# Engine orders of a chunked two-group decoder trunk rewritten: query sums, solver masks and block transfers

## The edit

The sums of squared queries and their product on GpSimd move from the even to the odd step, and so does the masking of V. In the even step og_turn has no sum ahead of it, the KK products and both decay rows come earlier, and go runs ahead of the second convolution. GpSimd normalises the gated group ahead of the solver. The first join on TensorE (l16) and the ones after it come one filler later. In the odd step the x transpose and og_turn move ahead of the ZG projection. The scratch tensor wd gets rows with a zeroed surround, filled once at the start, so that the solver's blocks come back in two transfers of 256-byte rows in place of 16 transfers of 64-byte rows; the two stores into it now write 64-byte rows in place of 1 KB rows. The lists of ScalarE and VectorE follow these orders.

```diff
     if it % 2 == 0:
         a = (("PJ0", pre1), ("PJ1", pre1), ("Z", tok), ("CV0", pre1), ("PJ2", pre1), ("CV1", pre1),
              ("PJ3", pre1), ("VG", tok), ("XT", turn), ("ZG", tok), ("OP0", main), ("OP1", main))
-        tb = (("CUM", pre1), ("KHT", main), ("QSUM", pre1), ("OGT", main))
...
         a = (("PJ0", keys), ("PJ1", keys), ("CV0", keys), ("Z", tok), ("CV1", keys), ("PJ2", pre2), ("PJ3", pre2),
-             ("GR", keys), ("VG", tok), ("CV2", pre2), ("ZG", tok), ("CV3", pre2), ("GT", keys), ("XT", turn),
+             ("GR", keys), ("VG", tok), ("CV2", pre2), ("CV3", pre2), ("XT", turn), ("ZG", tok), ("GT", keys),
              ("OP0", main), ("OP1", main))
-        tb = (("KTR", pre2), ("KHT", main), ("KSUM", keys), ("OGT", main), ("VTR", pre2))
+        tb = (("KTR", pre2), ("QSUM", pre2), ("KHT", main), ("KSUM", keys), ("OGT", main), ("VTR", pre2))
...
     vd_d = nc.dram_tensor("vd", [8, 8, 16 * 128 + 16], F32, kind="Internal").ap()
-    wd_d = nc.dram_tensor("wd", [2, 8, 8, 16, 16], F32, kind="Internal").ap()
+    wd_d = nc.dram_tensor("wd", [2, 64, 16 * 64 + 16], F32, kind="Internal").ap()
...
+        def xy_rows(half):
+            return XY16[64 * half:64 * half + 64].rearrange("p x c h j -> p (x c h) j")
+
+        def wd_rows(half):
+
+            return bass.AP(wd_d.tensor, 4 * 1040 * half, [[64, 64], [8 * 1040, 16], [1, 64]])
...
+            for half in range(2):
+                e.dma_start(out=wd_rows(half), in_=xy_rows(half)).then_inc(S["w_zero"], 16)
...
                     e.wait_ge(S["sol_ready"], b + 1)
-                    e.dma_start(out=wd_d[1].rearrange("c b j i -> (c b) (j i)"), in_=Wq[:]).then_inc(S["w_out"], 16)
-                    e.dma_start(out=wd_d[0].rearrange("c b j i -> (c b) (j i)"),
-                                in_=Xq[:].rearrange("q j i -> q (j i)")).then_inc(S["w_out"], 16)
+                    for x, src in ((1, Wq[:].rearrange("q (j i) -> q j i", j=16)), (0, Xq[:])):
+                        dst = bass.AP(wd_d.tensor, 64 * 1040 * x, [[1040, 64], [64, 16], [1, 16]])
+                        e.dma_start(out=dst, in_=src).then_inc(S["w_out"], 16)
                     e.wait_ge(S["w_out"], 32 * (b + 1))
-                    for m in range(8):
-                        for x in range(2):
-                            dst = XY16[16 * m:16 * m + 16, x, :, :, 16 * (m % 4):16 * (m % 4) + 16]
-                            e.dma_start(out=dst.rearrange("p c h j -> p (c h) j"),
-                                        in_=wd_d[x, :, m].rearrange("c j i -> j c i")).then_inc(S["xy_in"], 16)
+                    for half in range(2):
+                        e.dma_start(out=xy_rows(half), in_=wd_rows(half)).then_inc(S["xy_in"], 16)
...
                 e.wait_ge(S["ssqD_ready"], c + 1)
-                e.wait_ge(*emptied("tb", "QSUM", 2 * (c // 2) - 2))
+                e.wait_ge(*emptied("tb", "QSUM", 2 * (c // 2) - 1))
...
-                    if pre1:
-                        e.wait_ge(S["v_out"], 32 * (b + 1))
-                        for cc_ in range(2):
-                            ins = tt(V[:, cc_], V[:, cc_], mask16[:].unsqueeze(1).broadcast_to([128, 4, 128]), ALU.mult)
-                        ins.then_inc(S["vmask_ready"], 1)
+                    if main:
+                        norm_scale_G(c)
                     if pre1:
                         e.wait_ge(S["vq_in"], 16 * (b + 1))
                         stepped(e.tensor_copy(out=Wq[:, 1:240:34], in_=Vq[:, 1:240:34]))
                         join_pairs()
                         join(4)
-                        e.wait_ge(*a_read("CV1", it))
-                        e.wait_ge(*filled("tb", "KSUM", it - 1))
-                        tt(sqs[:], qT[:, b % 2], qT[:, b % 2], ALU.mult).then_inc(S["sqq_ready"], 1)
-                    if main:
-                        norm_scale_G(c)
-                    if pre1:
                         join(8)
                         e.tensor_copy(out=Xq[:], in_=q_ap(Wq, 256, 0, [[1, 16], [16, 16]])).then_inc(S["sol_ready"], 1)
                     if it == 14:
...
                         halo_out("PJ0", it)
+                    if pre2:
+                        e.wait_ge(S["v_out"], 32 * (b + 1))
+                        for cc_ in range(2):
+                            ins = tt(V[:, cc_], V[:, cc_], mask16[:].unsqueeze(1).broadcast_to([128, 4, 128]), ALU.mult)
+                        ins.then_inc(S["vmask_ready"], 1)
+                    if keys:
                         halo_out("PJ1", it)
                     row_scale(c - 1)
+                    if pre2:
+                        e.wait_ge(*a_read("CV1", it - 1))
+                        e.wait_ge(*filled("tb", "KSUM", it - 2))
+                        tt(sqs[:], qT[:, b % 2], qT[:, b % 2], ALU.mult).then_inc(S["sqq_ready"], 1)
                     if it == -1:
                         conv_weights(0, 2, 0)
                         conv_weights(0, 2, 1)
...
-                            e.wait_ge(*filled("tb", "QSUM", it - 1))
+                            e.wait_ge(*filled("tb", "QSUM", it))
                         tt(sqs[:], kT[:], kT[:], ALU.mult).then_inc(S["sqk_ready"], 1)
                     if pre2:
```

The list of TensorE:

```diff
+                    if pre1:
+                        decay_rows(it, 0)
+                        decay_rows(it, 1)
...
                         z_of(c)
                     if pre1:
-                        decay_rows(it, 0)
                         pj(it, 1, b, Q_, 256)
-                        decay_rows(it, 1)
...
+                    if pre1:
+                        cross(it, 0, "KK", lambda h: kT[:, h, 0:128])
+                        cross(it, 1, "KK", lambda h: kT[:, h, 128:256])
...
                     if pre1:
-                        cross(it, 0, "KK", lambda h: kT[:, h, 0:128])
-                        cross(it, 1, "KK", lambda h: kT[:, h, 128:256])
...
+                    if main:
+                        go(c)
+                    if pre1:
                         conv(it, 1)
                     if main:
                         kv(c)
-                        go(c)
...
-                    if pre1:
+                    if main:
...
+                        conv(it, 1)
+                    if pre2:
                         bank_free("tb", "QSUM", it)
                         e.wait_ge(S["sqq_ready"], b + 1)
                         for j in range(8):
                             ins = mm(TB[:, j:j + 1], sqs[:, j % 4, (j // 4) * 128:(j // 4 + 1) * 128], ones_bf[:])
                         ins.then_inc(S["tb_filled"], 1)
                     if main:
-                        og_turn(c)
-                    if tok:
-                        token_major("ZG", it, ZG_)
-                    if main:
...
-                        e.wait_ge(S["xy_in"], 256 * (b + 1))
+                        ga(c)
+                    if pre2:
+                        pj(it, 2, b, V_, 0)
+                        e.wait_ge(S["xy_in"], 32 * (b + 1))
                         e.wait_ge(S["vmask_ready"], b + 1)
                         l16_p(it)
                     if main:
-                        ga(c)
-                    if pre2:
-                        pj(it, 2, b, V_, 0)
+                        kv(c)
+                    if pre2:
+                        pj(it, 3, b, V_, 256)
                         l16_xy(it, 0)
                         l16_xy(it, 1)
-                    if main:
-                        kv(c)
-                    if pre2:
-                        pj(it, 3, b, V_, 256)
-                    if pre2:
-                        l32_p(it)
                     if keys:
                         if k == 0:
                             e.wait_ge(S["w8_ready"], 1)
@@ -1009,6 +1019,8 @@
...
                         go(c)
+                    if pre2:
+                        l32_p(it)
                     if tok:
                         token_major("VG", it, VG_)
...
                     if pre2:
                         l64_p(it)
+                        conv(it, 3)
+                        l64_y(it)
+                    if turn:
+                        turn_x(it)
+                    if main:
+                        og_turn(c)
                     if tok:
                         token_major("ZG", it, ZG_)
-                    if pre2:
-                        l64_y(it)
-                        conv(it, 3)
                     if keys:
...
                         ins.then_inc(a_sem("GT", it, "filled"), 1)
-                    if main:
-                        og_turn(c)
-                    if turn:
-                        turn_x(it)
                     if pre2:
                         w_of(it, 0)
-                        w_of(it, 1)
                     if main:
                         out_proj(it, 0)
                     if pre2:
...
+                    if pre2:
+                        w_of(it, 1)
                     if main:
                         out_proj(it, 1)
```

(120 more changed lines are left out.)

1 line of the change is left out of this document (removed).

## The computation

```python
# DEPTH 2, SEQ 2048, D_MODEL 1024; per layer one input projection of 3608 columns
dn_q, dn_k, dn_v, dn_z, dn_b, dn_a, g_q, g_k, g_v, g_z, g_r = split(x @ w_in)
dn_qkv = silu(causal_short_conv([dn_q, dn_k, dn_v], conv_w))      # 4 taps
q = l2norm(cq) * DN_DK ** -0.5; k = l2norm(ck)                    # 4 heads of 128
decay = where(causal, exp(G_i - G_j), 0)                          # chunks of 64
lower = eye + where(strict, (k*beta) @ k.T * decay, 0)
u, w = triangular_solve(lower, [v*beta, k*beta*exp(G)])           # unit lower triangle
attn = (q @ k.T) * decay
# scan over chunks: v_new = u - w S; o = (q exp(G)) S + attn v_new; S = S exp(G_last) + k_dec.T v_new
o_gla = gla_chunked(g_q, g_k, g_v, log_sigmoid(g_r @ w2 + b) / 16)
o = [rmsnorm(o_dn) * silu(dn_z), rmsnorm(o_gla) * silu(g_z)]
x = layer_norm(alpha * x + o @ w_out)
```

## The kernel as it stood

| | before |
|---|---|
| time, median of 3 runs | 1403.48 us (1397.03 to 1424.05) |
| the profiled execution's own time | 1399.07 us |
| its span on the slowest core | 1397.3 us |
| busy: PE / DVE / ACT / POOL | 1055.2 / 594.8 / 537.0 / 502.6 us |
| granted clock, core 1 (slowest) / core 7 (fastest) | 0.856 / 0.893 |
| chain that ended last | PE 44%, POOL 16%, DMA 12%, issue 9%, SPq 7%, ACT 6%, DVE 3% |
| from issue to landing, median | vd<-V 2.6, Vq<-vd 2.9, wd<-Wq 3.4, wd<-Xq 3.6, XY<-wd 1.9 us (x256) |

### Its profile

One profiled execution on the slowest core, in us unless ns is written; L12 is line 12 of the kernel. 1 busy time (PEld: TensorE's weight loads), 2 busy tenths in 40 slices (PEclk: granted clock), 3 DMA queues, 4 the chain that ended last, 5 costly groups with the idle time before them and its releaser, 6 DMA issues.

```text
span 1397.3 us, 34718 instructions; the slowest of 8 cores (1368.2 to 1397.3 us)
## 1 busy us (share of the span) xinstructions
PE 1055.2 (76%) x12240; PEld 754.3 (54%) x12240; DVE 594.8 (43%) x1210; ACT 537.0 (38%) x1459; POOL 502.6 (36%) x1051
## 2 busy tenths in 40 slices
PE   1637798897878889787675859868787879788674
PEld 1525575665656566565553646646565657566441
DVE  0111344545344453544443245444544455455454
ACT  1403435252443525343251533525353443535142
POOL 7350513415251341536243243241525242342411
PEclk9868887778988777899897889989998989989796
DMA  9952111201111120223637162120111111111110
GB/s 102 164 84 51 33 55 41 62 20 37 55 44 51 41 62 11 46 63 68 108 71 106 48 130 63 41 60 11 47 56 45 51 41 55 33 55 33 46 39 31
DMA packets 114149, 78.96 MB, mean 57 GB/s; under 512 B 64288, under 2 KB 101184, under 8 KB 113984
## 3 DMA queue, kind: packets, MB, share of 16 engines
q0 software_dynamic: 27552, 27.38, 14.3%
q1 hardware_dynamic: 86432, 49.37, 12.8%
HBM read 76.84 MB, written 27.26 MB: 75 GB/s over the span
## 4 chain that ended last, share of the span: by engine, by line
PE 44%; POOL 16%; DMA 12%; issue 9%; SPq 7%; ACT 6%; DVE 3%; POOLq 1%; ACTq 0%; DVEq 0%
PE A L657 28%; PE I L657 11%; POOL s L356 8%; SPq L349 6%; DMA wd<-Xq 3%; DMA XY<-wd 3%; DMA vd<-V 3%; DMA Vq<-vd 2%; POOL sqs L356 2%; POOL rs L356 2%; DMA convw<-conv_wt 2%; ACT L1063 2%; PE RA L657 1%; POOL V L356 1%; ACT og L1063 1%
## 5 line engine op out<-in xcount | busy, mean ns | idle before, releaser
L657 PE MATMUL A<-xT,w 128*128 128x256 bf16 (+1 forms) x2176 | 290.4, 292 | 41.2 <-DVE qhz L1260 23.7
L657 PEld LDWEIGHTS A<-xT,w 128*128 128x128 bf16 (+1 forms) x2176 | 217.4, 104 | 84.7 <-issue 46.8
L657 PE MATMUL A<-w,xT 128*128 128x512 bf16 x768 | 213.1, 428 | 30.3 <-DVE raw L1267 16.9
L657 PE MATMUL A<-w,oT 128*128 128x512 bf16 x512 | 147.5, 447 | 41.8 <-ACT gA L1063 37.2
L657 PEld LDWEIGHTS A<-w,xT 128*128 128x128 bf16 x768 | 78.4, 108 | 122.0 <-issue 77.3
L461 POOL CAST halo<-raw 128x6 fp32r<-128x6 f32 x96 | 18.0, 188 | 312.2 <-DVE raw L1267 182.0
L657 PE MATMUL A<-raw,dgw 128*128 128x256 f32 x768 | 120.8, 302 | 6.0 <-POOL dgw L356 2.7
L657 PEld LDWEIGHTS A<-w,oT 128*128 128x128 bf16 x512 | 55.5, 112 | 117.9 <-issue 86.0
L657 PEld LDWEIGHTS A<-raw,dgw 128*128 128x128 f32 x768 | 102.7, 199 | 11.8 <-issue 8.7
L1260 DVE SCALAR_TENSOR_TENSOR xr<-xr,A 128x512 f32<-128x512 f32 x64 | 43.9, 687 | 143.6 <-PE A L657 143.3
L1063 ACT ACTIVATE oT<-TB,gain 128x512 bf16<-128x512 bf16 x64 | 40.3, 681 | 115.2 <-PE TB L805 115.2
(11 more groups left out here) (183 smaller groups left out, 2214.3 us busy)
## 6 DMA issues: line engine op xcount, KB each, us to landing
xr<-x SPq DMA_DIRECT2D x32, 512.0 KB, 3.9
w<-w_in POOLq DMA_DIRECT2D x14, 1024.0 KB, 21.0
xa<-x POOLq DMA_DIRECT2D x32, 256.0 KB, 4.1
vd<-V SPq DMA_DIRECT2D x32, 256.0 KB, 2.6
x<-xr SPq DMA_DIRECT2D x16, 512.0 KB, 3.8
y<-xr SPq DMA_DIRECT2D x16, 512.0 KB, 3.3
w<-w_out POOLq DMA_DIRECT2D x4, 1024.0 KB, 24.7
XY<-wd SPq DMA_DIRECT2D x256, 8.0 KB, 1.9
```

What stands on the lines that cost most here:

```text
L657: return e.matmul(out, lhsT=lhsT, rhs=rhs, start=start, stop=stop)
```

## Measured

New time over old: 0.904, so faster.

The kernel with the change took 1266.06 us (median of 4, 1260.33 to 1271.78) against 1400.25 us for the kernel before (1397.03 and 1403.48); the ratio is 0.904 with a 95% interval of 0.896 to 0.912. In some executions one die shows a lower granted clock and the time is some per cent longer (1424.05 and 1427.60 us for the kernel before), and the times of kernels in this document are medians of the other executions, which the ratios use too. The profiled execution took 1260.33 us, with a span of 1258.5 us on core 1, the same core as before.

A forecast was written before the change was run, and what follows sets the result against it. TensorE was taken to bound the kernel: 206 - 24 - 16 - 24 = about 142 us less waiting, plus 16 us from the clock, gave some 1245 us, raised to 1260 us for missed waits; range 1205 to 1325 us.

The forecast's parts named there:

- Five waits of TensorE, 206 us within reach, to be added up.: Fixed stalls in each pair of steps, 230.8 us together; less 24.4 us in the pipeline's filling, 206 us were in reach.
- The net gain in waiting, put at 142 us,: On TensorE: 206 us in reach, less 24, 16 and 24 us of new or remaining waits, about 142 us.
- the new wait for the gated output: TensorE's wait showing behind the removed waits for sqs and qn: 1.5 us each, 24 us over 16 pairs.
- The wait for the blocks: TensorE's wait for the solver's blocks, with TensorE arriving about 8 us sooner: 1 us left per pair, 16 us.
- The other new waits: Other small waits of TensorE (P1, XY, OP0): 1.5 us, 24 us in total.
- The clock, put at 16 us,: Shorter idle of TensorE keeps some busy stretches at full speed: 1 us per pair, 16 us gained.
- the 15 us that the forecast had added for missed waits: Allowance for new waits missed in the rewritten lists, taking the estimate from some 1245 to 1260 us.
- The clock as a gain to be added: Clock of 0.66 around TensorE's stalls, 0.64 in a busy stretch; shorter idle was to add 16 us to the waiting gain.
- The way to the other side,: 64-byte stores and rows read back land late, each pair stands 10 us more for l16, about 1435 us; slower: 0.04.

## Looking back

### Why the prediction came true in its time and not in its steps

The forecast was 1260 us, and the kernel took 1266.06 us. The direction, the places and the time came out; the model behind the sum, by which the waits of TensorE add up, did not, nor did the size of its waiting term.

- **The main cause.** The kernel repeats one pair of steps. In it a way leads from the key products (KK) through the solver (store and read back, GpSimd's joins, store and read back) to the first join on TensorE (l16), and the rest of TensorE's list leads from there to the next KK. The change moved work of TensorE from behind l16 to beside the solver and took waits out of both parts. On the slowest cores l16 to the next KK took 40.2 us before and 31.7 us after, and KK to l16 took 41.1 and 40.6 us. The pair went from 81.2 to 72.2 us, and 14 such pairs make 126 us of the 138.8 us by which the span fell. The way itself did not become shorter: on core 7 the last block landed 40.1 us behind KK before and 40.0 us after. Two transfers for the blocks in place of 16 brought it 1.8 us forward, and GpSimd's solver ended 1.5 us later behind KK (25.3 to 26.8 us). TensorE was busy beside the way for 31.3 us in place of 27.3 us, and behind it for 30.1 us in place of 35.5 us.

- **What the parts are worth.** With only the transfers, the mask of V behind the solver, the early KK and the later joins the kernel took 1328.73 us, 0.951 of before, which is half of the gain; with the query sums moved and the norm of the gated group ahead of the solver as well it took 1279.18 us, 0.914; the full change is at 0.904. With the 16 transfers put back into the full change it took 1313.07 us, 0.947, so in the full change the transfers are worth some 4 of the 9.6 points. How much belongs to the early KK, to the later joins and to the mask was not measured one by one.

- **"Five waits of TensorE, 206 us within reach, to be added up."** This is the step that failed. They were partly one wait seen at several places. With only the query sums moved and the norm ahead of the solver, the transpose of the gated outputs (og_turn) waited 31 us for its input in place of the 131 us for sqs and qn that had stood ahead of it, but the wait for the blocks rose from 36.6 to 111.2 us and the time fell by only 0.7%. The same two edits gave 3.7 points in the kernel in which the transfers were two and TensorE had more work beside the solver.

- **The net gain in waiting, put at 142 us,** was 81.2 us on core 1 (342.1 to 260.9 us of standing) and 103.0 us on core 7 (349.8 to 246.8 us). The waits for gA, qn and qhz did go (39.7, 38.2 and 23.7 us to 0.4, 0.4 and 0.7 us), and the new wait for the gated output was sized well (24 us forecast, 31.0 us measured). Two terms were too small. The wait for the blocks was put at 16 us and was 35.8 us: the two issues cost 1.29 us as forecast (1.5 us), but the stores landed after 4.8 us and not 3.4 us, and the reads took 5.2 us to land. The other new waits were put at 24 us; the moved sums alone wait 24.4 us in the odd step, and the wait for raw, behind the solver on GpSimd, another 18.6 us beside its long first wait.

- **The clock, put at 16 us,** gave 57.6 us of busy time on core 1 (1055.2 to 997.6 us for the same products, mean clock 0.856 to 0.934). But core 1 had the lowest clock of that one execution of the kernel before, and most of the 57.6 us is this low clock and not the change. Core 7, with 0.893 before and 0.926 after, gained 16.3 us (1018.4 to 1002.1 us), which is the forecast's size. On core 1, from whose rows the forecast was made, 61 us too much in waits and 42 us too little in the clock offset each other, and the 15 us that the forecast had added for missed waits cover most of the rest. That 1260 us came so near is in part luck.

- **The clock as a gain to be added** was argued from a stall with a low clock around it, and it isn't a gain by itself. With 24 idle products in the two stalls of each even step of the kernel before, the clock rose to 0.92 and the real work took less of TensorE (22.5 us less on core 7), and the time was 1404.12 us, 1.2% longer than before, with 44.9 us more of waiting for the blocks. That the higher clock pays only where TensorE doesn't reach the end of the solver's way too early fits this run, and no other run tests it.

- **The way to the other side,** late 64-byte stores that cost each pair 10 us at l16, was real in kind (the stores landed 1.4 us later) and outweighed: stores and reads together brought the blocks 1.8 us sooner than 16 transfers did in the changed kernel.

### What to carry to other kernels

Waits in the list of one engine can't be added up when a chain through other engines starts and ends in that list: mark the two events, measure both distances in each pair, and ask of each edit which of the two it shortens. Work that stands behind the chain's end is worth moving beside the chain, even if most waits in between stay; edits that only bring the engine sooner to the chain's end can pay little until there is other work beside the chain (0.7 points here before that, 3.7 points after). A low clock behind a stall is a symptom to be priced by a run, since filling the stall can restore the clock and give nothing.

### What was not expected of the hardware

After the change the same product on GpSimd, rs from vv and mhalf, took 2.05 us where it had taken 1.01 us, and its mean over 64 went from 1011 to 1416 ns:

```profile
957.13 1.28 DVE L1273 SCALAR_TENSOR_TENSOR xr<-xr,mv,lng 128x1024 f32<-128x1024 f32 x1
...
958.51 1.28 DVE L1273 SCALAR_TENSOR_TENSOR xr<-xr,rstd,lnb 128x1024 f32<-128x1024 f32 x1
958.61 2.05 POOL L365 TENSOR_TENSOR rs<-vv,mhalf 128x4 f32<-128x4 f32 x1
```

It began 0.10 us behind the start of an operation of VectorE with two inputs from SBUF, when 1.18 us of that operation were left, and took 1.04 us longer than usual. All 64 of each kernel, before and after (shortest, median and longest in ns):

```profile
L356 POOL TENSOR_TENSOR rs<-vv,mhalf x64: 1006/1009/1051, 151.7 to 1377.1; 128x4 f32<-128x4 f32 x64
...
L365 POOL TENSOR_TENSOR rs<-vv,mhalf x64: 1006/1015/2065, 146.3 to 1238.5; 128x4 f32<-128x4 f32 x64
```

Of the 64 after the change 25 took longer than 1.2 us, and each of them began inside one of the two operations on xr that the rows above show. The 20 that began inside an operation of VectorE with one input in PSUM (qhz from A and gA, or ag from RA and a mask) took 1.01 to 1.05 us, as before. The Trainium skill, page "SBUF — State Buffer", section "Who interferes with whom", says that a VectorE instruction with two SBUF inputs contends with a GpSimd instruction that reads SBUF, and that the order of issue decides which of the two is blocked. These rows agree with both. The changed order puts the norm of the rows beside the norm of the gated group, and that microsecond lies on the way to the solver.
